# Pooling mixer on VectorE, another order of the first loads, and split last convolution groups in a two-layer encoder

## The chip, the cores and the metric

The kernel runs on all eight cores of one Trainium2 chip, one sequence of the batch on each; the cores exchange nothing. The time is that of the slowest core in device microseconds. A core has five instruction queues that run side by side and wait for each other through semaphores: TensorE (PE: matmuls into PSUM, eight banks of 128 x 512 fp32), VectorE (DVE), ScalarE (ACT), GpSimd (POOL, small arithmetic and the loads that cast fp32 to bf16) and SyncE (SP, the other loads, stores and transposes by DMA).

## What is computed

```python
def conformer_conv(a, gate, conv_w, conv_b, ln_g, ln_b):
    u = a * sigmoid(gate)
    u = depthwise_conv(u, conv_w, width=31) + conv_b
    return silu(layernorm(u, ln_g, ln_b))

def multiscale_pool(p, pool_w, pool_scale):   # 4 groups of 128 channels, windows 2, 4, 8, 16
    # window of offsets -w/2 .. w/2-1, clipped at the borders
    pooled = win_sum / count - y
    return einsum('bsgc,gcd->bsgd', pooled, pool_w) * pool_scale

def even_mixer(h, w_in, ...):
    z = h @ w_in                               # (B, S, 1536)
    a, gate, p = z[..., :512], z[..., 512:1024], z[..., 1024:]
    return concat([conformer_conv(a, gate, ...), multiscale_pool(p, ...)]) @ w_out

for l in range(2):
    h = rmsnorm(x, mix_norm_g[l])
    x = x + (even_mixer(h, ...) if l == 0 else odd_mixer(h, ...))
    h = rmsnorm(x, ffn_norm_g[l])
    x = x + (silu(h @ w_gate[l]) * (h @ w_up[l])) @ w_down[l]
return rmsnorm(x, final_norm_g)
```

The sequence has 4096 positions and 1024 channels, the feed-forward part 2816 inner ones. The change touches layer 0 (`even_mixer`) and the first quarter of the feed-forward after it. Layer 1 stays.

## The kernel before

The sequence is cut into 32 tiles of 128 positions, NT in the code. They aren't taken in natural order: a tile t below 16 holds, for 128 values of q, the positions 16 q + t of the first half, and t from 16 on the same of the second half (this is how x is laid out for the kernel). `BIG` is the resident buffer with 32 tiles of 8 x 128 bf16 columns; each tile has two halves of 4 x 128 with a dependency of its own (dB[t][0] and dB[t][1]). Each instruction waits for those that wrote what it reads and for those that still use what it overwrites; on its own queue it runs in program order.

**Opening and projections.** For each tile: a load of x (`n_load`, SP), square and sum on ACT with two small steps on POOL (`nrm.stat`), scaling by the norm and the gain vector on DVE (`nrm.scale`, L393), a transpose into BIG (by the PE with an identity matrix for tiles below 8, by DMA after), and then three projections of 8 matmuls over 512 columns. `p_proj` computes the pooling input p, evicts it on ACT and stores it into DRAM in natural order (pdr). `ag` computes gate and value (WG and WA of w_in), a sigmoid on ACT and their product on DVE into U; `ag_half` does this by halves of 256 columns for tiles 0 to 3. The weights come in five POOL transfers: WP whole, then WG and WA by halves; the loads of x2 to x5 wait until WP has landed, those of x6 on until the first half of WA has. Six PSUM banks are handed out in turn (k.nb = 6), since two hold the gain vector.

**Transposes of U and pooling.** U is transposed by 16 DMAs into UT, eight for each half of the sequence (`u_tr`). `pool_bank` reads p back from DRAM in natural order and multiplies it, per 128 positions, with banded 128 x 128 matrices that hold window sum, division and "minus the token", also for both neighbours: 32 banks with 376 matmuls in all, evicted by ACT and DVE in turn.

**Convolution.** For each of 16 groups of 32 channels and each half of the sequence (`conv`), one bias matmul and 12 of 128 columns; ACT evicts into z (L422). DVE makes the weights of a group (`wgen`, L824) into one of two buffers. In the last four groups `wfold` multiplies the pooling weights into w_out.

**Prologue and feed-forward.** Layer norm statistics of z (`ln_stat`, `ln_norm`), silu with a PE transpose (`ln_silu`), and output projection of tiles 0 to 7 (`op.mm`, two parts of 8 matmuls for the first two tiles) follow. Then `ffn` runs over four chunks c of eight tiles. In each, 22 steps j: `up` for two groups of four tiles (16 matmuls each), silu on ACT, product on DVE into gT (L510); between the steps a table places the output projection of the next eight tiles, in c = 0 the layer norm of the others too. The down phase (`s_mm`) goes through wd[0] to wd[21] for each tile, 44 matmuls. POOL loads the up weights four steps ahead (`W.fetch`, wgu; the load for step j + 4 waits until the PE is through with step j) and in c = 0 the down weights wd by the table wd_at:

```python
        wd_at = {j: [j] for j in range(6)}
        for n in range(6, NJ):
            wd_at.setdefault(6 + (2 * (n - 6)) // 3, []).append(n)
```

Of the kernel before, what the change touches and what calls it, by code (L numbers as in the profile page):

```python
# [229 lines left out]
def make_consts():  # L230
    c = {}
    wins = (2, 4, 8, 16)
    band = np.zeros((4, 5, 128, 128), dtype=np.float64)
    for g, w in enumerate(wins):
        half = w // 2
        for v, (tile, dt) in enumerate([(5, 0), (0, 0), (NT - 1, 0), (5, -1), (5, 1)]):
            for tl in range(128):
                t = tile * 128 + tl
                lo = min(max(t - half, 0), S - 1)
                hi = min(max(t + half - 1, 0), S - 1)  # L240
                cnt = hi - lo + 1
                for j in range(lo, hi + 1):
                    jt, jl = divmod(j, 128)
                    if jt == tile + dt:
                        band[g, v, jl, tl] += 1.0 / cnt
                if dt == 0:
                    band[g, v, tl, tl] -= 1.0
    band = band[:, :, :, NAT]
    c["band"] = runs(band.transpose(2, 0, 1, 3).astype(np.float32))
# [53 lines left out]
def build():  # L303
# [11 lines left out]
    with ExitStack() as es:  # L315
# [173 lines left out]
        def ffn(l, W, op, nrm, gfin, xr, src, src_dep, bg=None, pre_down3=None, bgd=None, wdt=None, wd_at=None, pro=None):  # L489
# [5 lines left out]
            for c in range(4):  # L495
# [100 lines left out]
                for j, tg in order:  # L596
# [835 lines left out]
```

How the kernel before makes its waits and increments, by code:

```python
    def wait(self, sem, val):  # L29
        k = id(sem)
        if self.seen.get(k, 0) >= val:
            return
        self.e.wait_ge(sem, val)
        self.seen[k] = val
# [1 line left out]
    def sig(self, ins):  # L36
        self.cnt += 1
        ins.then_inc(self.sem, 1)
        return (self.sem, self.cnt)
# [136 lines left out]
    def dma(self, q, pairs, reads=(), writes=(), addw=(), own=None, transpose=False):  # L176
        self._pre(q, reads, writes, addw)
        own = own or (list(writes) + list(addw))[0]
        key = (q.name, own.key)
        if key not in self.dmas:
            self.nsem += 1
            self.dmas[key] = [self.es.enter_context(self.nc.semaphore("ds%d" % self.nsem)), 0]
        s = self.dmas[key]
        for (o, i) in pairs:
            ins = q.e.dma_start(out=o, in_=i, transpose=True) if transpose else q.e.dma_start(out=o, in_=i)
            s[1] += 16
            ins.then_inc(s[0], 16)
        ev = (s[0], s[1])
        self._post(ev, reads, writes, addw)
        return ev
```

## Time and profile before

| | us |
|---|---|
| median of 3 runs | 2595.93 (2594.85 to 2596.8) |
| profiled execution, its own time | 2597.54 |
| its span on the slowest core, core 1 | 2596.1 |
| spans of the eight cores | 2591.2 to 2596.1 |
| TensorE busy | 2542.7 |
| VectorE busy | 837.4 |
| ScalarE busy | 628.6 |
| GpSimd busy | 404.3 |

The profile shows one execution on one core. Busy is the time in which an engine works on an instruction; matmuls overlap, so a mean of 379 ns for 512 columns stands for a new one every 216 ns. The granted clock is the share of 2.4 GHz that TensorE ran at. In a timeline, a row gives the start, the duration of a merged group, engine, line, operation, what it writes and reads, the count, and in brackets the idle time before it with what ended it. A DMA row on a queue (SPq, POOL) is the issue, not the transfer; "to landing" is the time from issue until the data are there.

### The profile page before, as it was taken

Reading aid. Unit: us, or ns where it says so; the run is one execution under the profiler, and the core shown is the slowest. Engines: PE = TensorE matmul, PEld = TensorE weight load, DVE = VectorE, ACT = ScalarE, POOL = GpSimd, SP = SyncE. Lnnn points to the kernel's source line nnn. Section 1 sums busy time; section 2 is a strip of 40 time slices with the busy share of each in tenths; the row PEclk is TensorE's granted clock in tenths of the full one; section 3 lists DMA queues with packets and bytes.
Section 4 is the critical chain, followed back from the end, with each engine's and each line's share of the span. In section 5 each row is a group of like instructions: output and inputs, shape, how many; then the busy total and the mean of one; then the engine's idle time right before and its main releaser. Section 6 shows DMA issues by size and latency. Waiting matters only on the chain.

```text
span 2596.1 us, 38890 instructions; the slowest of 8 cores (2591.2 to 2596.1 us)
## 1 busy us (share of the span) xinstructions
PE 2542.7 (98%) x12955; PEld 1205.2 (46%) x12955; DVE 837.4 (32%) x1280; ACT 628.6 (24%) x1094; POOL 404.3 (16%) x701
## 2 busy tenths in 40 slices
PE   6999899999999999999999999999999999999998
PEld 3447444444444444444444474444444444444443
DVE  3425543223222222212224674232222222222212
ACT  3434543132111111111133363211111111211111
POOL 1200232101110111011023531210111011101100
PEclk8999999999999999999999999999999999999999
DMA  8986599856763896456461467994476457634522
GB/s 175 230 168 127 139 150 186 145 159 123 132 132 133 137 165 138 134 78 89 127 140 35 109 121 156 163 160 112 106 132 121 117 118 126 126 108 100 80 43 98
DMA packets 318541, 333.52 MB, mean 128 GB/s; under 512 B 146432, under 2 KB 276368, under 8 KB 318224
## 3 DMA queue, kind: packets, MB, share of 16 engines
q0 software_dynamic: 122096, 118.40, 33.7%
q1 hardware_dynamic: 186608, 203.72, 28.2%
q10 hardware_dynamic: 9648, 8.92, 1.1%
q8 instruction: 113, 1.85, 0.3%
q14 instruction: 76, 0.62, 0.1%
HBM read 331.92 MB, written 83.89 MB: 160 GB/s over the span
## 4 chain that ended last, share of the span: by engine, by line
PE 95%; DMA 3%; issue 1%; DVE 1%; ACT 0%; POOL 0%; SPq 0%; DVEq 0%; ACTq 0%; POOLq 0%
PE ps L171 95%; DMA pdr<-pst 1%; DMA w_in<-ev_w_in 1%; DMA xin<-x 0%; DMA xr<-x 0%; DMA xres<-xr 0%; DMA BIG<-hb 0%; DVE vt L1178 0%; DVE bst L855 0%; DVE xr L484 0%; DVE A L424 0%; ACT pst L422 0%; DVE bst L1163 0%; ACT BIG L902 0%; POOL rs L373 0%
## 5 line engine op out<-in xcount | busy, mean ns | idle before, releaser
L171 PE MATMUL ps<-BIG,wgu 128*128 128x512 bf16 x5632 | 1226.0, 379 | 0.0
L171 PEld LDWEIGHTS ps<-BIG,wgu 128*128 128x128 bf16 x5632 | 550.5, 98 | 662.6 <-issue 0.3
L171 PE MATMUL ps<-wd,gT 128*128 128x512 bf16 x2816 | 609.1, 379 | 0.0
L510 DVE TENSOR_TENSOR gT<-tmp,ps 128x512 bf16<-128x512 f32 x352 | 241.8, 687 | 842.2 <-PE ps L171 814.5
L171 PEld LDWEIGHTS ps<-wd,gT 128*128 128x128 bf16 x2816 | 275.6, 98 | 332.2
L508 ACT ACTIVATE tmp<-ps 128x512 f32<-128x512 f32 x352 | 209.2, 594 | 777.0 <-PE ps L171 733.3
L171 PE MATMUL ps<-w_in,BIG 128*128 128x512 bf16 (+1 forms) x1344 | 289.7, 373 | 6.3 <-ACT pst L422 4.3
L185 POOL DMA_DIRECT2D wgu<-ffn_wgu x176 | 134.1, 762 | 852.6 <-PE ps L171 823.7
L171 PE MATMUL ps<-w_out,BIG 128*128 128x512 bf16 x1024 | 233.9, 382 | 3.6 <-ACT BIG L902 1.5
L387 ACT ACTIVATE hb<-xr 128x1024 bf16<-128x1024 f32 x80 | 84.5, 1057 | 552.7 <-DVE xr L533 275.0
L171 PEld LDWEIGHTS ps<-w_in,BIG 128*128 128x128 bf16 x1344 | 131.9, 99 | 151.2 <-issue 11.1
L371 POOL TENSOR_TENSOR ssb<-ssb,epsd 128x1 f32<-128x1 f32 x159 | 31.5, 198 | 1026.2 <-ACT hb L387 638.7
L533 DVE TENSOR_TENSOR xr<-xr,ps 128x1024 f32<-128x1024 f32 x63 | 77.0, 1221 | 311.8 <-PE ps L171 311.8
L171 PEld LDWEIGHTS ps<-w_out,BIG 128*128 128x128 bf16 x1024 | 100.2, 99 | 123.9 <-issue 8.1
L484 DVE TENSOR_TENSOR xr<-xr,ps 128x1024 f32<-128x1024 f32 x55 | 67.2, 1221 | 144.6 <-PE ps L171 139.8
L542 ACT ACTIVATE hb<-xr 128x1024 bf16<-128x1024 f32 x31 | 32.8, 1057 | 273.5 <-DVE xr L533 273.5
L373 POOL TENSOR_TENSOR ssb<-ssb,cst 128x1 f32<-128x1 f32 x159 | 88.2, 555 | 23.6 <-POOL ssb L371 1.1
L393 DVE SCALAR_TENSOR_TENSOR hb<-xr,ssb,gbc 128x1024 bf16<-128x1024 f32 x32 | 41.1, 1284 | 82.6 <-POOL ssb L373 82.6
L545 DVE SCALAR_TENSOR_TENSOR xr<-xr,ssb,gbc 128x1024 f32<-128x1024 f32 x31 | 39.8, 1284 | 81.8 <-POOL ssb L373 81.8
L393 DVE SCALAR_TENSOR_TENSOR hb<-xr,ssb,ps 128x1024 bf16<-128x1024 f32 x48 | 61.2, 1274 | 0.0
L171 PE MATMUL ps<-BIG,w_in 128*128 128x512 bf16 x256 | 60.5, 379 | 0.0
L717 DVE TENSOR_TENSOR U<-sg,ps 128x512 bf16<-128x512 f32 x28 | 19.2, 687 | 96.0 <-PE ps L171 46.5
(130 smaller groups left out, 1110.3 us busy)
## 6 DMA issues: line engine op xcount, KB each, us to landing
wgu<-ffn_wgu POOLq DMA_DIRECT2D x176, 512.0 KB, 6.5
xr<-xr SPq DMA_DIRECT2D x59, 512.0 KB, 4.0
xin<-x SPq DMA_DIRECT2D x32, 512.0 KB, 6.2
xr<-xres SPq DMA_DIRECT2D x32, 512.0 KB, 4.7
xnat<-xr SPq DMA_DIRECT2D x32, 512.0 KB, 3.4
out<-xr SPq DMA_DIRECT2D x31, 512.0 KB, 2.9
xr<-x SPq DMA_DIRECT2D x28, 512.0 KB, 5.9
xres<-xr SPq DMA_DIRECT2D x28, 512.0 KB, 4.1
```

The costliest lines, as they stand in the source:

```text
L171: ins = self.nc.tensor.matmul(o, lhsT=l, rhs=r, start=st, stop=sp)
L185: ins = q.e.dma_start(out=o, in_=i, transpose=True) if transpose else q.e.dma_start(out=o, in_=i)
L371: k.op(pool, lambda e: e.tensor_tensor(out=o, in0=i, in1=ec, op=ALU.add), reads=reads + [d_epsd, d_cst_], writes=[d])
L373: k.op(pool, lambda e: e.tensor_tensor(out=o, in0=o, in1=cst_[:, 0, 0:m], op=ALU.pow), writes=[d])
L387: k.op(act, lambda e: e.activation(out=h, in_=ap, func=AF.Square, accum_out=ssb[:, s, :]), reads=[dep], writes=[d_h, d_ss[s]])
L393: k.op(dve, lambda e: e.scalar_tensor_tensor(out=h, in0=ap, scalar=ssb[:, s, :], in1=self.gbc, op0=ALU.mult, op1=ALU.mult), reads=[dep, d_ ...
L484: k.op(dve, lambda e: e.tensor_tensor(out=x, in0=x, in1=ps[:, b:b + 2, :].rearrange("p b n -> p (b n)"), op=ALU.add), reads=[psd[b], psd[b ...
L508: k.op(act, lambda e: e.activation(out=tmp[:], in_=ps[:, bl[0], :], func=AF.Silu), reads=[psd[bl[0]]], writes=[d_tmp])
L510: k.op(dve, lambda e: e.tensor_tensor(out=gT[:, j, tg * 512:(tg + 1) * 512], in0=tmp[:], in1=ps[:, bl[1], :], op=ALU.mult), reads=[d_tmp, ...
L533: k.op(dve, lambda e: e.tensor_tensor(out=x, in0=x, in1=ps[:, b:b + 2, :].rearrange("p b n -> p (b n)"), op=ALU.add), reads=[psd[b], psd[b ...
L542: k.op(act, lambda e: e.activation(out=h, in_=x, func=AF.Square, accum_out=ssb[:, s, :]), reads=[d], writes=[d_h, d_ss[s]])
L545: k.op(dve, lambda e: e.scalar_tensor_tensor(out=x, in0=x, scalar=ssb[:, s, :], in1=gfin[0], op0=ALU.mult, op1=ALU.mult), reads=[d_ss[s]] ...
```

## The change

1. *Pooling.* p is no longer stored, reloaded and multiplied with banded matrices. `pq` computes it transposed (channels on partitions) for four tiles at a time, 32 matmuls of 512 columns, and evicts it on ACT into a free half of BIG. `pool_units` then makes the window sums on DVE in fp32 by doubling steps (offset 1, 2, 4, 8 for the four groups) and a last step that divides and subtracts, for each of two quarters of a half: 28 units for a half of the sequence. Those of the first half run beside tiles 17 to 29, two a tile, and two more after; those of the second half run in c = 0 of the feed-forward, one a step from j = 5 and three from 11 on. Small border steps use a table `pedge`. pq(6) and pq(7) come after the last `ag`.
2. *Opening.* x1 to x7 are loaded by POOL without a wait for the weights, between the halves of WG and WA; WP comes last. The gain vector comes as one row and is spread to PSUM by two fp32 matmuls. Tiles 0 to 3 are done as `gate` and `val` by halves. 12 and 3 x 5 warming matmuls instead of 26.
3. *Convolution.* Four weight buffers, eight PSUM banks; wfold in groups 8 to 11; groups 12 to 15 do half 0 of all four first, with `ln_stat` and `ln_norm` of tiles 0 to 3 between the halves 1. The load of w_out waits for the last transposes of U.
4. *Down weights.* The second half's sums lie where wd[0] to wd[5] belong, so these load in steps 19 to 21.

```diff
-        for i, hs in ((WP, (0, 1)), (WG, (0,)), (WA, (0,)), (WG, (1,)), (WA, (1,))):
...
-            k.dma(sp, [(x, T["x"][t])], reads=[] if t < 2 else d_w[WP] if t < 6 else [d_w[WA][0]], writes=[d])
...
+            gate = [] if t < 8 else [d_w[WA][1]] if t < 10 else d_w[WP]
+            k.dma(pool if t < 8 else sp, [(x, T["x"][t])], reads=gate, writes=[d])
...
+        def pq_mm(tq, g):
             b = k.banks(1)
...
+            ts = range(4 * tq, 4 * tq + 4)
+            k.mm([(ps[:, b, :], w_in[:, WP, kk, g * 128:(g + 1) * 128], BIG[:, 4 * tq:4 * tq + 4, kk, :], kk == 0,
+                   kk == 7) for kk in range(8)], reads=d_w[WP] + [x for t in ts for x in dB[t]], writes=[psd[b]])
+            return b
...
+                    def first(sl=sl, q0=q0, g=g, col=col):
+                        ja, qa = (1, q0) if col is not None else (0, q0 - 1)
+                        jb, qb = (66, q0 + 65) if sl == 0 else (65, 128)
+                        tt(S0[:, 0:15, ja:jb], X(0, 15, g, qa, qb), X(1, 16, g, qa, qb), ALU.add, dX(0, 16),
+                           writes=[dS0])
...
+                        def level(cur=cur, nxt=nxt, sh=sh):
+                            (a, da), (b_, db) = cur, nxt
+                            tt(b_[:, 0:16 - sh, :], a[:, 0:16 - sh, :], a[:, sh:16, :], ALU.add, [da], writes=[db])
+                            tt(b_[:, 16 - sh:16, 0:65], a[:, 16 - sh:16, 0:65], a[:, 0:sh, 1:66], ALU.add, [da],
+                               addw=[db])
...
+                            k.op(dve, lambda e: e.scalar_tensor_tensor(
+                                out=out_(o0, o1, q0, q0 + 64), in0=s_ap, scalar=1.0 / w, in1=X(o0, o1, g, q0, q0 + 64),
+                                op0=ALU.mult, op1=ALU.subtract), reads=[dS] + dX(o0, o1), addw=wr(o0, o1))
...
+            if 17 <= t < 30:
+                for fn in units[:2]:
+                    fn()
+                units = units[2:]
...
+        for i in range(13, 16):
+            conv(i, 0)
+        k.op(act, lambda e: e.activation(out=silw[:, 0:2], in_=silw[:, 0:2], func=AF.Silu), writes=[d_silw])
+        ln_stat(0)
+        conv(12, 1)
+        ln_stat(1)
+        conv(13, 1)
+        ln_norm(0)
+        conv(14, 1)
+        conv(15, 1)
+        ln_norm(1)
...
-        wd_at = {j: [j] for j in range(6)}
+        wd_at = {19 + n: [2 * n, 2 * n + 1] for n in range(3)}
```

The order on TensorE in the opening, before (w_in are projection weights, hb normalised tiles that are transposed):

```order
L171 MATMUL ps<-warm_54 128x512 x26
L171 MATMUL ps<-ident_53,hb_106 128x128 x16
L171 MATMUL ps<-w_in_60,BIG_43 128x512 x8
L171 MATMUL ps<-ident_53,hb_106 128x128 x8
L171 MATMUL ps<-w_in_60,BIG_43 128x512 x8
```

and after the change:

```order
L171 MATMUL ps<-warm_54 128x512 x12
L171 MATMUL ps<-grow_59,ones_12_60 128x512 x2
L171 MATMUL ps<-ident_53,hb_88 128x128 x8
L171 MATMUL ps<-warm_54 128x512 x5
L171 MATMUL ps<-ident_53,hb_88 128x128 x8
L171 MATMUL ps<-warm_54 128x512 x5
L171 MATMUL ps<-ident_53,hb_88 128x128 x8
L171 MATMUL ps<-warm_54 128x512 x5
L171 MATMUL ps<-w_in_63,BIG_43 128x256 x24
L171 MATMUL ps<-ident_53,hb_15_89 128x128 x8
L171 MATMUL ps<-w_in_63,BIG_43 128x256 x64
```

Three tiles are transposed before the first projection matmul, and this is one of a gate half.

GpSimd's queue at the end of the up phase of c = 0 (steps 16 to 21), before:

```order
L185 DMA wd_3980<-ffn_wd 128x2x512
L185 DMA wgu_3456<-ffn_wgu 128x4x512 x2
L371 TENSOR_TENSOR ssb_44<-ssb_44,epsd_49 128x1
L373 TENSOR_TENSOR ssb_44<-ssb_44,cst_3_45 128x1
L185 DMA wgu_3456<-ffn_wgu 128x4x512 x3
```

and after the change:

```order
L185 DMA wd_3488<-ffn_wd 128x2x512
L185 DMA wgu_2804<-ffn_wgu 128x4x512 x2
L357 TENSOR_TENSOR ssb_44<-ssb_44,epsd_49 128x1
L359 TENSOR_TENSOR ssb_44<-ssb_44,cst_3_45 128x1
L185 DMA wgu_2804<-ffn_wgu 128x4x512
L185 DMA wd_3488<-ffn_wd 128x2x512 x2
L185 DMA wgu_2804<-ffn_wgu 128x4x512
L185 DMA wd_3488<-ffn_wd 128x2x512 x2
L185 DMA wgu_2804<-ffn_wgu 128x4x512
L185 DMA wd_3488<-ffn_wd 128x2x512 x2
```

Six down weights stand behind the wgu loads of steps 19, 20 and 21.

VectorE beside tiles 27 to 29 of the projections after the change (psum_w are the sums, U the gating product); before, only the U rows and the scalings of x stood there:

```order
L379 SCALAR_TENSOR_TENSOR hb_88<-xin_51,ssb_44,ps 128x1024
L719 TENSOR_TENSOR U_99<-sg_97,ps 128x64x8
L753 TENSOR_TENSOR psum_w_1310<-psum_w_1310 128x924
L753 TENSOR_TENSOR psum_w_1310<-psum_w_1310 128x2x65
L753 TENSOR_TENSOR psum_w_1310<-psum_w_1310 128x792
L753 TENSOR_TENSOR psum_w_1310<-psum_w_1310 128x4x65
L719 TENSOR_TENSOR U_99<-sg_97,ps 128x64x8
L827 SCALAR_TENSOR_TENSOR BIG_43<-psum_w_1310,BIG_43 128x12x64
L827 SCALAR_TENSOR_TENSOR BIG_43<-psum_w_1310,BIG_43 128x4x64
L753 TENSOR_TENSOR psum_w_1310<-BIG_43 128x15x65
L753 TENSOR_TENSOR psum_w_1310<-BIG_43 128x64
```

Between two gating products stand two units, each of two large instructions or one large and small ones.

## Rows read from the trace of the kernel before

**Rows 1.** The page's busy time by engine: us, share, instructions.

```profile
PE 2542.7 (98%) x12955; PEld 1205.2 (46%) x12955; DVE 837.4 (32%) x1280; ACT 628.6 (24%) x1094; POOL 404.3 (16%) x701
```

**Rows 2.** Table by stage: stretch, length, busy by engine, granted clock, DMA share, GB/s.

```profile
17.00:50.00 33.00, 18.12 (x101) 8.87 (x102) 15.67 (x13) 10.97 (x20) 5.16 (x14) 0.76 1.10 244
...
208.00:231.00 23.00, 21.26 (x378) 20.95 (x375) 15.03 (x22) 9.56 (x16) 0.00 (x0) 1.00 0.82 145
...
269.50:286.50 17.00, 11.61 (x49) 4.66 (x48) 8.17 (x21) 10.37 (x19) 3.57 (x8) 0.80 0.04 16
...
312.30:498.00 185.70, 183.32 (x883) 84.01 (x881) 71.68 (x120) 62.41 (x105) 47.10 (x77) 1.00 0.99 170
```

**Rows 3.** Timeline of TensorE from the opening to the pooling matmuls.

```profile
17.74 3.57 PE L171 MATMUL ps<-w_in,BIG 128*128 128x512 bf16 x8 [1.92 <-DMA w_in<-ev_w_in]
29.48 1.01 PE L171 MATMUL ps<-ident,hb 128*128 128x128 bf16 x8 [8.16 <-DVE hb L393]
30.61 3.14 PE L171 MATMUL ps<-w_in,BIG 128*128 128x512 bf16 x8
...
76.64 131.39 PE L171 MATMUL ps<-w_in,BIG 128*128 128x512 bf16 x608 [1.42 <-ACT pst L422]
207.86 4.63 PE L171 MATMUL ps<-band,p_sb 128*128 128x128 bf16 x80
```

**Rows 4.** Groups by line and form: the pooling matmuls.

```profile
L171 PE MATMUL ps<-band,p_sb 128*128 128x128 bf16 x376 | 21.3, 219 | 1.7 <-DVE BIG L424 1.7
```

**Rows 5.** ScalarE squaring x2 and x9 (timeline); then w_in's issues and landings.

```profile
25.60 1.06 ACT L387 ACTIVATE hb<-xin 128x1024 bf16<-128x1024 f32 x1 [13.41 <-DMA xin<-x]
...
49.95 1.06 ACT L387 ACTIVATE hb<-xin 128x1024 bf16<-128x1024 f32 x1 [0.61 <-ACT pst L422]
...
L185 POOL DMA_DIRECT2D w_in<-ev_w_in x5: 903/918/928, 2.4 to 5.9; - x5
...
DMA to landing us min/median/max: 15.0/25.1/44.1
```

**Rows 6.** U's last transposes (timeline), their landing, and that of tiles' transposes.

```profile
209.72 15.20 SPq L185 DMA_TRANSPOSE UT<-U  x8
...
DMA to landing us min/median/max: 3.1/4.5/6.8
...
BIG<-hb SPq DMA_TRANSPOSE x24, 6.2
```

**Rows 7.** Groups by form on VectorE: total and mean ns of one, idle before.

```profile
L533 DVE TENSOR_TENSOR xr<-xr,ps 128x1024 f32<-128x1024 f32 x63 | 77.0, 1221 | 311.8 <-PE ps L171 311.8
...
L393 DVE SCALAR_TENSOR_TENSOR hb<-xr,ssb,gbc 128x1024 bf16<-128x1024 f32 x32 | 41.1, 1284 | 82.6 <-POOL ssb L373 82.6
...
L717 DVE TENSOR_TENSOR U<-sg,ps 128x512 bf16<-128x512 f32 x28 | 19.2, 687 | 96.0 <-PE ps L171 46.5 <-ACT hb L387 32.9 <-ACT sg L715 16.6
...
L867 DVE SCALAR_TENSOR_TENSOR rs<-mv,rs 128x2 f32<-128x2 f32 x8 | 1.2, 155 | 2.6 <-POOL rs L373 2.6
```

**Rows 8.** Step 21: GpSimd and TensorE (timelines); landings of the 22 wd loads.

```profile
498.89 0.74 POOL L185 DMA_DIRECT2D wgu<-ffn_wgu  x1 [6.31 <-PE ps L171]
...
498.03 27.14 PE L171 MATMUL ps<-wd,gT 128*128 128x512 bf16 x125
...
DMA to landing us min/median/max: 4.8/8.2/13.6
```

**Rows 9.** Timeline of all engines from the last convolution matmuls to the output projection.

```profile
268.93 0.59 PE L171 MATMUL ps<-w_out,pwT 128*128 128x512 bf16 x2
...
270.24 1.27 DVE L855 BATCH_NORM_STATS2 bst<-z 128x6 f32<-128x512 f32 x2
...
270.42 3.61 PE L171 MATMUL ps<-w_out,BIG 128*128 128x512 bf16 x16 [0.90 <-ACT w_out L422]
...
273.49 1.52 ACT L875 ACTIVATE vn<-z,rs 128x512 bf16<-128x512 f32 x2 [1.70 <-DVE rs L867]
...
280.01 6.43 PE L171 MATMUL ps<-w_out,BIG 128*128 128x512 bf16 x16 [1.54 <-ACT BIG L902]
```

More of the change, by code:

```diff
@@ L232, in make_consts @@
     wins = (2, 4, 8, 16)
-    band = np.zeros((4, 5, 128, 128), dtype=np.float64)
+    edge = np.zeros((4, 2, 8))
     for g, w in enumerate(wins):
         half = w // 2
[L236 to L249, printed above, removed]
+        for o in range(half):
+            edge[g, 0, o] = 1.0 / (o + half)
+        for n, o in enumerate(range(17 - half, 16)):
+            edge[g, 1, n] = 1.0 / (16 - o + half)
+    c["pedge"] = np.ascontiguousarray(np.broadcast_to(edge.reshape(1, 4, 2, 8), (128, 4, 2, 8))).astype(np.float32)
     c["ident"] = np.eye(128, dtype=np.float32)
@@ L430, in load_w_in, with load_w_out @@
             return w, d
-        def load_w_out(name, off):
+        def load_w_out(name, off, after=()):
             w, d = k.buf("w_out", off, [D], BF16, 8)
@@ new lines, in ptmp, with tr_in @@
+        def ptmp(off):
+            S, d = k.buf("psum_w", off, [16, 66], F32, 2)
+            ed, d_ed = k.buf("pedge", off + 8448, [4, 2, 8], F32)
+            su, d_su = k.buf("psub", off + 8704, [8], F32)
+            k.dma(sp, [(ed[:], T["pedge"])], writes=[d_ed])
+            return [(S[:, 0], d[0]), (S[:, 1], d[1])], ed, d_ed, su, d_su
+        def tr_in(t):
+            nrm.scale(t)
+            nrm.tr_pe(t, ident, d_ident, t % 2)
+        n_stat(0)
+        w_load(WA, 0)
+        n_stat(1)
@@ new lines, in build @@
+        tr_in(0)
+        warmup(5)
+        n_load(4)
+        n_stat(2)
+        tr_in(1)
+        warmup(5)
+        w_load(WG, 1)
+        n_stat(3)
+        tr_in(2)
+        warmup(5)
+        n_load(5)
+        w_load(WA, 1)
+        for t in range(3):
+            gate(t, 0)
+        tr_in(3)
+        n_load(6)
+        n_load(7)
+        val(0, 0)
+        val(1, 0)
+        gate(3, 0)
+        n_stat(4)
+        val(2, 0)
+        val(3, 0)
+        w_load(WP, 0)
+        w_load(WP, 1)
@@ new lines, in build @@
+        nrm.scale(4)
+        for t in range(3):
+            gate(t, 1)
+        nrm.tr_pe(4, ident, d_ident, 0)
+        gate(3, 1)
+        n_stat(5)
+        gate(4, 0)
+        val(4, 0)
+        n_load(8)
+        n_load(9)
+        nrm.scale(5)
+        for t in range(4):
+            val(t, 1)
+        nrm.tr_pe(5, ident, d_ident, 1)
+        gate(4, 1)
+        n_stat(6)
+        val(4, 1)
+        nrm.scale(6)
+        ag(5)
+        nrm.tr_pe(6, ident, d_ident, 0)
+        n_stat(7)
@@ L1036, in pre1, with pool_next, mid0 @@
             w1["w"], w1["d"] = load_w_in("od_w_in", 160 * KB)
+        pu = []
+        def pool_next(n):
+            for _ in range(n):
+                if pu:
+                    pu.pop(0)()
+        def mid0(c, j):
+            if c == 0 and j >= 11:
+                pool_next(1)
         def bg0(c, j):
```

373 lines of the change are left out of this document (218 added, 155 removed).

## The prediction

> **What bounds the kernel now.** I read the page's busy shares first: TensorE is busy for 2542.7 us, 98% of the span [rows 1]. So only two things can move the time by much: TensorE work that disappears, and the 50-odd us in which TensorE has nothing to do or runs at 1.2 GHz. The table by stage [rows 2] says where these lie. From 312.3 to 498 us (first up phase of the first feed-forward) TensorE is busy for all but 2.4 us of 185.7, at 1.00 of its 2.4 GHz. The loss sits in the opening (17 to 50 us: 18.12 busy of 33, granted clock 0.76) and between convolution and output projection (269.5 to 286.5 us: 11.61 busy of 17, clock 0.80). The stretch 208 to 231 us is full, but with the pooling matmuls that the change deletes. The last view is GpSimd's queue beside TensorE at the end of the up phase [rows 8], where the change adds something.
>
> **Opening.** Both kernels run the same projection work, by the code 32 tiles x 24 matmuls of 512 columns (halves counted as halves); from 76.64 us on 608 of them take 131.39 us, 0.216 us each [rows 3]. 768 x 0.216 is 166 us; projection ends at 207.9 us. So 42 us are not projection. The rows show why: the first eight matmuls start at 17.74, the next eight only at 30.61 us [rows 3], since x2 comes at 25.6 us [rows 5], behind the pooling weights (2 MB) for whose landing its load waits.
> In the new order x1 to x3 go first and gate and value weights come as 1 MB halves (fp32 in DRAM; the page shows the bf16 size), so TensorE can start on four tiles with 3 MB loaded and has enough to never stop again once the second gate half is there: x0 to x4, two gate halves, one value half, 5.5 MB. Arrival rate: the last w_in half lands at 50 us (issued at 5.9, longest landing 44.1), when the tenth tile, x9, is squared too at 49.95 [rows 5]; with the 0.5 MB of the gain that is 11.5 MB in 47 us after a start at 3 us, 0.245 MB/us. That gives 3 + 5.5/0.245 = 25.5 us. Before it, 8 half groups of 8 matmuls are done (8 x 0.9 us); left are 768 - 32 = 736 matmuls, 159 us, some 2 us of transposes, and I put 3 us for the low clock at the start and a short wait for the second value half. End at about 190 us against 207.9: **-18 us**. Bounds: -22 if the 3 us are not lost and the data come 1 us sooner; -12 if GpSimd, which now issues four of these loads only after the squares of the tiles before have come through its two small norm steps, issues each 1.5 us late.
> The gain row of the norm now comes as 4 KB and two matmuls instead of a 512 KB load and a 1.2 us VectorE pass; both are done long before the first gate weights land, so I cost it at nothing.
>
> **Pooling matmuls.** 376 recorded matmuls, 21.3 us busy, plus a 1.7 us wait [rows 4]: the stretch from 207.86 to 230.85 us, **-23 us**. Two things were hidden under it. The eight transposes of the second half of U are issued over 15.2 us from 209.72 and land 4.5 us later [rows 6], in all some 19 us after the last gating product. Now 64 deferred projection matmuls (pq(6), pq(7): 13.8 us) lie there, and convolution wants only the first transposed block at once; its evictions want all eight, but eight PSUM banks hold 8.7 us of it. 13.8 + 8.7 is 22.5, so 3 us are spare: 0 here, up to 3 us if transposes are slower. The stores and reloads of p through DRAM go too; no one waits for them any more.
>
> **Pooling on VectorE.** Prices from [rows 7]: 687 ns for 512 elements, 1221 for 1024, thus about 0.15 us + 1.04 ns an element; a scalar_tensor_tensor of 1024 is 1.28 us, and a two-element one 0.155. A half of the sequence is 28 units. First step (975 + 64 elements and two tiny ones): 1.65 us x 8; doubling step (two parts, about 1050 elements): 1.4 us x 12; final step: 1.5 us x 8, with 4 x 0.47 for borders: 44 us a half, 1.5 us a unit, 88 us in all, and 16 evictions of 0.69 us removed. Nothing here is on TensorE unless VectorE falls behind.
> First half: two units a tile from tile 17 to 29. VectorE then has 3.0 + 0.69 + 1.27 = 5.0 us a tile, TensorE 3.46, plus 6.9 at tiles 19 and 23 where pq runs. Over tiles 17 to 31 with pq(6) and pq(7) TensorE needs 79 us, VectorE 44 + 15 x 0.69 + 11 x 1.27 + 4.4 = 73. It fits in sum, but between tiles 24 and 29 VectorE gets 6.5 us behind, as much as six banks bear, and a tile's transpose (landing 6.2 us after its issue [rows 6]) has then hardly 3 us of slack. I take **+3 us**, bounds 0 and 8.
> Second half: one unit a step j from 5, three from 11 on. VectorE was busy for 71.68 of 185.7 us there [rows 2], so 44 us more fit. **+1 us** for gating products that come late, bounds 0 and 4.
> The Trainium skill, page "SBUF — State Buffer", section "SBUF: two separate sides", says that a VectorE instruction with two SBUF inputs and a GpSimd instruction that reads SBUF exclude each other for the whole instruction. By that rule each small GpSimd step of a tile's norm could wait up to one unit's instruction, about 1.1 us, twice a tile, which would use up the 3 us of slack; no row here shows such a pair, and the sum would end 5 us higher by it, still within the bound of 8.
>
> **End of the convolution.** Before, statistics of the first rows start only when all groups are done: from 268.93 TensorE has two last fold matmuls, 16 + 16 of output projection and four groups of small transposes, and is through at 286.44 [rows 9], the last 16 at half clock (6.43 us against 3.61). Now groups 12 to 15 do half 0 first, so 4.4 us of half 1 lie under the chain that [rows 9] shows: statistics 1.27 us from 270.24, and some 2 us later normalisation, 1.52 us from 273.49. Followed through with these durations, half 1 ends at 4.4, transposes at 6.3, first 16 at 9.9, second transposes 10.7, second 16 at 14.3 after the end of half 0. That is 9.9 us after the convolution; before it was 16.9, from 269.5: **-7 us**, bounds -5 and -9.
>
> **The new wait.** wd[0] to wd[5] lie where the second half's sums are kept, so their loads move from steps 0 to 5 to steps 19, 20 and 21, two each, and each pair stands behind a wgu load that waits for TensorE to finish its step. Step 21's wgu load is issued at 498.89 [rows 8], when the up phase is over; at its 0.74 us an issue wd[4] and wd[5] are issued at 499.6 and 500.4. But TensorE starts the down phase at 498.03 and wants wd[5] after five matmuls, at 499.1. A wd load lands in 4.8 us at least, 8.2 median, 13.6 at most [rows 8]. With 4.8 the wait is 6.5 us, with 13.6 it is 15. The queue holds 2 MB a step then, which at the rate above is over a step's 6.9 us, so I take near 9.5 and 1.5 more for the clock afterwards (a pause of 8.16 us at 21 us was followed by 8 matmuls in 3.14 us instead of 1.9 [rows 3]): **+11 us**, bounds 6.5 and 15. What is late next: nothing, the other 16 wd tiles are there.
> The Trainium skill, "DMA: Bandwidth & Descriptors", section "Anatomy of one DMA — SWDGE (gpsimd) path", gives a fit of 2.0 us plus bytes over 436 KB per us, an estimate of 3.2 us for 512 KB read. By that the wait would be 5 us and the total 6 us lower. The trace does not agree: its quickest is 4.8.
>
> **Sum.** -18 - 23 + 3 + 1 - 7 + 11 = -33 us. The profiled execution took 2597.54 us, 1.4 us over its span and 1.6 over the median 2595.93; the change lies inside the span, so I take it off the median: 2563 us.
>
> **Rivals.**
> *A. The opening gives little.* Twelve transfers in one queue, with small GpSimd norm steps between their issues, might start as slowly as the first weights did. For it: the first 2 MB took 15.0 us [rows 5]. Against: from 10 us on the queue is never empty. If projection ends at 205, the sum is -18: 2578 us.
> *B. Short landing.* Down weights land near 5 us and the opening takes its best bound: -33 - 4 - 4 = -41, and with no VectorE lag 2552 us.
> *C. VectorE becomes the bound: slower.* The instructions have short rows and strides that no row of before has. The first half leaves VectorE 79 - 29 = 50 us for 28 units, 1.8 us each; the second some 75 us, 2.7 each. At 3 us a unit the first half is 33 us late and the second 9: 2563 - 4 + 42, about 2601 us. It decides from 2.8 us a unit, nearly twice my price. Against it: all comparable rows go by element count.
> *D. Late transposes.* VectorE's lag makes tiles 26 to 31 late one after another: 12 us more, 2575 us.
>
> **Chances.** Forecast 0.67, A 0.13, B 0.10, C 0.04, D 0.06. Range: 2550 holds B's centre, 2579 holds A's and D's; about 2 in 10 stay out. A difference of 0.2% (5 us) is about what can be told from no change. Below 2591 lie all but C: faster 0.94, same 0.02, slower 0.04.
>
> **What would show it.** Opening: second gate half's first matmul near 26 us, last projection matmul near 190; if near 205, A. Pooling: no band matmuls, convolution starts right after the projections; units of 1.4 to 1.6 us, if 2.8, C. TensorE idle in front of projection matmuls between tiles 24 and 31, released by a transpose or a gating product, is the +3; over 10 us is D. Convolution tail: about 10 us from its last matmul to the end of the first 32 of output projection, with no group at half clock. Down phase: one pause in its first ten matmuls, released by the wd load, 8 to 10 us long; without it my reading of GpSimd's queue is wrong and 11 us come back.

## The result, and the profile after

The changed kernel is faster, but by less than half of what was forecast: its time stands to that of before as 0.9943, 95% interval 0.9926 to 0.996, which is -14.8 us (-10.4 to -19.2) where -33 was predicted; the medians lie 12 us apart. The runs lie between 2575.67 and 2585.76 us, median 2584.17, and both the 2563 us of the forecast and its range (up to 2579) miss that median. The profiled execution took 2575.67 us, its slowest core (core 4) 2573.9. Executions in which some cores ran at a granted clock of 0.81 for long stretches are left out here and below, except that the ratios of e5, e6 and e7 in the table of experiments still hold two, two and three of them.

One thing stands beside the time. Before, the eight cores of a run lay within some 5 us; now they lie 9 to 19 us apart, at mean clocks from 0.987 to 0.994, and the last one is core 4, 5, 3, 0 or 6, and 3 again.

The page's busy time, to be held against [rows 1]:

```profile
PE 2518.9 (98%) x12446; PEld 1188.9 (46%) x12600; DVE 895.5 (35%) x1454; ACT 619.6 (24%) x1083; POOL 413.2 (16%) x708
```

TensorE lost 24 us of work, VectorE gained 58. The table by stage of core 4 (columns as in [rows 2]), with stretches that fit this kernel: opening, projections, convolution, its tail, the up phase from 300 us on, first 15 us of the down phase:

```profile
17.00:50.00 33.00, 29.09 (x243) 21.57 (x245) 15.02 (x21) 14.57 (x28) 8.35 (x18) 1.00 0.99 196
50.00:193.00 143.00, 141.11 (x644) 64.11 (x656) 88.29 (x147) 51.61 (x98) 23.36 (x52) 1.00 0.79 155
193.00:239.00 46.00, 44.07 (x422) 29.64 (x424) 30.34 (x28) 22.95 (x41) 4.06 (x7) 0.81 0.49 92
239.00:256.00 17.00, 13.36 (x82) 6.89 (x85) 7.88 (x15) 14.98 (x27) 5.66 (x12) 1.00 0.52 137
300.00:461.00 161.00, 158.18 (x746) 72.29 (x753) 98.16 (x209) 54.58 (x93) 45.93 (x71) 1.00 0.92 160
461.00:476.00 15.00, 3.52 (x9) 0.96 (x9) 0.69 (x1) 0.00 (x0) 2.15 (x3) 0.64 1.07 166
```

The opening is dense (29.09 busy of 33, clock 1.00, against 18.12 and 0.76 in [rows 2]). Two rows are bad, and only one of them was foreseen: the convolution's clock is 0.81, and TensorE does next to nothing for 15 us when the down phase begins. Timeline of TensorE, core 4, opening to convolution:

```profile
19.28 2.78 PE L171 MATMUL ps<-w_in,BIG 128*128 128x256 bf16 x24
...
22.34 7.25 PE L171 MATMUL ps<-w_in,BIG 128*128 128x256 bf16 x64
...
178.64 13.98 PE L171 MATMUL ps<-BIG,w_in 128*128 128x512 bf16 x64
194.43 0.37 PE L171 MATMUL ps<-brow,onesr 1*128 1x512 bf16 x1 [1.82 <-ACT BIG L408]
...
197.34 0.60 PE L171 MATMUL ps<-brow,onesr 1*128 1x512 bf16 x1
197.88 1.46 PE L171 MATMUL ps<-Wc,UT 128*128 128x128 bf16 x12
```

The last projection matmul ends at 192.6 (207.9 in [rows 3]). Then TensorE waits 1.82 us: with six banks in the ring the first convolution group gets a bank that ScalarE is still emptying for pq(7). Every core has that wait. On core 0 the convolution behind it runs at full clock, a group of 12 in 0.84 us:

```profile
193.61 0.37 PE L171 MATMUL ps<-brow,onesr 1*128 1x512 bf16 x1 [1.82 <-ACT BIG L408]
193.92 0.84 PE L171 MATMUL ps<-Wc,UT 128*128 128x128 bf16 x12
```

On core 4 it is 1.46 us, that is 1.2 GHz, for 17.1 us by the records of the granted clock, and its convolution ends 8 us after core 0's. Two other cores (1 and 6) have 3.4 us of it, the other five none. Before, no core had any in this stage. The second bad row, TensorE and GpSimd's queue on core 4 at the end of the up phase:

```profile
461.68 0.38 PE L171 MATMUL ps<-wd,gT 128*128 128x512 bf16 x1
467.30 0.58 PE L171 MATMUL ps<-wd,gT 128*128 128x512 bf16 x1 [5.24 <-DMA wd<-ffn_wd]
468.90 0.59 PE L171 MATMUL ps<-wd,gT 128*128 128x512 bf16 x1 [1.01 <-DMA wd<-ffn_wd]
473.60 0.58 PE L171 MATMUL ps<-wd,gT 128*128 128x512 bf16 x1 [4.11 <-DMA wd<-ffn_wd]
475.24 25.07 PE L171 MATMUL ps<-wd,gT 128*128 128x512 bf16 x105 [1.06 <-DMA wd<-ffn_wd]
```

```profile
455.28 0.75 POOL L185 DMA_DIRECT2D wgu<-ffn_wgu  x1 [4.68 <-PE ps L171]
456.01 1.42 POOL L185 DMA_DIRECT2D wd<-ffn_wd  x2
462.18 0.74 POOL L185 DMA_DIRECT2D wgu<-ffn_wgu  x1 [4.75 <-PE ps L171]
462.91 1.42 POOL L185 DMA_DIRECT2D wd<-ffn_wd  x2
```

11.4 us in four waits, not one: for wd[2] to wd[5]. On the other cores the waits come to 11.2 to 16.3 us. The next views are the landings of the pairs issued at 456.0 and at 462.9:

```profile
DMA to landing us min/median/max: 11.2/11.6/12.1
```

```profile
DMA to landing us min/median/max: 10.5/11.0/11.5
```

The granted clock is at its lower level for 13.7 us on this core, from 465.3 to 479.0, and for 13.7 or 17.1 on the others. Most of this lies within the waits, where it costs next to nothing; the table by stage, core 4, first from the start of the low level to the last wait's end, then the rest of it:

```profile
465.30:475.20 9.90, 1.75 (x3) 0.31 (x3) 0.00 (x0) 0.00 (x0) 0.00 (x0) 0.50 1.09 163
475.20:479.00 3.80, 3.76 (x10) 1.39 (x11) 0.00 (x0) 0.00 (x0) 0.00 (x0) 0.51 0.19 39
```

The down phase of this quarter lasts 90.3 us (461.7 to 552.0), against 76.0 before (498.0 to 574.0): 11.4 us of waits and some 3 us of clock. On the other cores it lasts 89.8 to 95.7 us, and the part beyond waits is 2.8 to 4.2.

### The profile page after: what moved, and what is told of

Read it like the earlier page. It is cut to its first block, busy times and chain, and to the rows that moved or that the text cites. A ratio compares the mean times of both kernels' runs of the same rounds, so it can differ in the third digit from the quotient of the medians.

```text
span 2573.9 us, 38016 instructions; the slowest of 8 cores (2564.7 to 2573.9 us)
## 1 busy us (share of the span) xinstructions
PE 2518.9 (98%) x12446; PEld 1188.9 (46%) x12600; DVE 895.5 (35%) x1454; ACT 619.6 (24%) x1083; POOL 413.2 (16%) x708
## 4 chain that ended last, share of the span: by engine, by line
PE 95%; DVE 2%; issue 1%; DMA 1%; ACT 1%; POOL 0%; DVEq 0%; ACTq 0%; POOLq 0%
PE ps L171 95%; DMA wd<-ffn_wd 0%; DVE bst L998 0%; DMA xin<-x 0%; DVE hb L379 0%; ACT BIG L408 0%; DVE psum_w L753 0%; ACT BIG L1018 0%; DVE gT L496 0%; DVE BIG L410 0%; ACT tmp L494 0%; DVE xr L470 0%; ACT vn L1018 0%; ACT hb L373 0%; DVE vt L1350 0%
## 5 line engine op out<-in xcount | busy, mean ns | idle before, releaser
L171 PE MATMUL ps<-wd,gT 128*128 128x512 bf16 x2752 | 607.5, 380 | 14.8 <-DMA wd<-ffn_wd 11.4
L171 PE MATMUL ps<-w_in,BIG 128*128 128x512 bf16 (+1 forms) x1073 | 226.7, 363 | 6.6 <-ACT BIG L408 1.9
L171 PE MATMUL ps<-w_out,BIG 128*128 128x512 bf16 x968 | 219.7, 379 | 4.3 <-ACT BIG L408 1.4
L171 PEld LDWEIGHTS ps<-w_in,BIG 128*128 128x128 bf16 x1104 | 107.0, 98 | 116.3 <-issue 6.4
L171 PE MATMUL ps<-BIG,w_in 128*128 128x512 bf16 x512 | 116.7, 379 | 0.1
L171 PEld LDWEIGHTS ps<-BIG,w_in 128*128 128x128 bf16 x512 | 49.5, 98 | 56.7
L408 ACT ACTIVATE BIG<-ps 128x512 bf16<-128x512 f32 (+1 forms) x70 | 46.6, 709 | 86.6 <-PE ps L171 86.5
```

Of the source, the lines that this page charges most:

```text
L171: ins = self.nc.tensor.matmul(o, lhsT=l, rhs=r, start=st, stop=sp)
L408: k.op(act, lambda e: e.activation(out=o, in_=i, func=AF.Copy), reads=reads, writes=writes, addw=addw)
```

## Experiments

The theory after the first look, called P: the pause of TensorE ahead of the convolution lets the clock fall on some cores, and the convolution keeps it low for long. The rival, Q: the lost clock has another source. Times are set against the kernel before on the same chip; in us, a ratio is taken of 2596.

| run | median | ratio to before | 95% |
|---|---|---|---|
| changed kernel | 2584.2 | 0.9943 | 0.9926-0.9960 |
| e1 no pause | 2573.0 | 0.9909 | 0.9893-0.9925 |
| e4 before, with a pause | 2606.9 | 1.0044 | 1.0029-1.0058 |
| e5 = e1, wd last, 2 tiles | 2560.7 | 0.9896 | 0.9865-0.9927 |
| e6 = e1, no second half | 2552.2 | 0.9863 | 0.9829-0.9898 |
| e7 = e1, x on SyncE | 2580.1 | 0.9964 | 0.9937-0.9992 |
| e8 = e1, old tail | 2578.9 | 0.9933 | 0.9921-0.9945 |
| e13 = changed, plain copies | 2579.2 | 0.9936 | 0.9922-0.9950 |
| e14 = e13, pause filled | 2571.8 | 0.9907 | 0.9891-0.9923 |
| e15 = e13, e1, wd last, 3 tiles | 2553.7 | 0.9837 | 0.9823-0.9851 |
| e16 = e15, sums twice | 2603.0 | 1.0026 | 1.0015-1.0037 |
| e17 = e15, no first half | 2554.2 | 0.9842 | 0.9826-0.9857 |
| e18 = e15, pause in up phase | 2560.2 | 0.9861 | 0.9845-0.9876 |

For e5, e6 and e7 the text uses the medians. e6 leaves out the second half's pooling, e17 the first half's. e13 to e18 have plain DMAs in place of the transposing ones and so leave work out too: they are compared among themselves, and where one of them is set against another kernel the text says so. A form of the kernel that keeps the second half's sums elsewhere, so that wd[0] to wd[5] can come at steps 0 to 5, has no measured time: the place tried for them in SBUF was in use.

### The pause ahead of the convolution

e1, the changed kernel with eight banks two groups earlier:

```diff
+        k.nb = 8
         pq(6)
         pq(7)
```

> The changed kernel, with all eight PSUM banks already in the ring when the last two groups of pooling projections take theirs (before: six there, eight from the convolution on). The first convolution group then takes a bank that was emptied 4 projections earlier, so the wait of 1.82 us on ScalarE's eviction ahead of the convolution goes. Theory P (that pause lets the granted clock of some cores fall at the start of the convolution, whose matmuls of 128 columns then run at the lower level for 3 to 17 us): the pause is gone, no core shows the lower level inside the convolution, and the slowest core gains 1.8 plus 6 to 10, so 2574 to 2577. Rival Q (the clock is lost elsewhere): 1.8 us less, 2583, and the cores' spans stay some 20 us apart in a run.

8.8 us less than the changed kernel by the ratios (11 by the medians), and the cores of a run come within 4 to 7 us of each other again. In the profiled execution no core has the lower level inside the convolution; what is left on seven cores is one short drop (3.4 us) behind its last group, where TensorE waits for layer-norm rows. That is P's case, 1 us under the 2574 to 2577 that it named. e4 does the reverse to the kernel before:

```diff
+        pb = (k.bank_ptr - 1) % k.nb
+        for n in range(3):
+            k.op(act, lambda e: e.activation(out=pst[:, 0, :], in_=pst[:, 1, :], func=AF.Copy),
+                 reads=[psd[pb], d_pst[1]], writes=[d_pst[0]])
+        k.op(act, lambda e: e.activation(out=onesr[:], in_=onesr[:], func=AF.Copy), reads=[d_pst[0]],
+             writes=[d_onesr])
         z0, d_z0 = k.buf("z0", 64 * KB, [512], F32, 16)
```

> The kernel before, with a chain of four short ScalarE steps (some 2 us) between the last pooling matmul and the first convolution group. Theory P: the cores show the lower clock level inside the convolution, and the slowest core gets 2 + 6 to 10 us longer, 2604 to 2608. Rival Q: 2 us longer, 2598 to 2599, with no lower level in the convolution.

The pause came out as 3.09 us and the kernel 11.4 us longer, with the cores now 7 to 14 us apart. TensorE on core 5, first convolution groups:

```profile
231.42 0.58 PE L171 MATMUL ps<-brow,onesr 1*128 1x512 bf16 x1 [3.09 <-ACT onesr L929]
231.93 1.46 PE L171 MATMUL ps<-Wc,UT 128*128 128x128 bf16 x12
```

The stretch 240 to 256 us in the middle of the convolution, core 5, first of the kernel before, then of e4 (columns as in [rows 2]):

```profile
240.00:256.00 16.00, 15.20 (x181) 10.42 (x179) 11.73 (x8) 8.09 (x14) 0.00 (x0) 1.00 0.46 83
```

```profile
240.00:256.00 16.00, 16.00 (x113) 10.94 (x111) 7.62 (x5) 4.78 (x8) 0.00 (x0) 0.50 0.19 28
```

Clock 1.00 before, 0.50 with the pause, though TensorE is busy all of the 16 us. So a pause is enough to make the loss, in a kernel that didn't have it. Whether it is the standing still or the order of banks, e14 tells; e13 is its base.

```diff
-            ins = q.e.dma_start(out=o, in_=i, transpose=True) if transpose else q.e.dma_start(out=o, in_=i)
+            if transpose:
+                i = i.rearrange("p (a b) -> p a b", b=128)
+            ins = q.e.dma_start(out=o, in_=i)
```

> A base for three others: the changed kernel with each of its 136 transposing DMAs replaced by a plain DMA of the same bytes (work left out: tiles from 8 on, the values for the convolution and later rows stay untransposed, so the output is another). All matmuls, waits and other loads stay. Transposes land 4 to 7 us after issue in the changed kernel and are issued some tiles ahead, so the time should be that of the changed kernel, 2575 to 2587, with the same pause ahead of the convolution and the cores of a run 10 to 20 us apart. If it isn't, the transposes themselves cost something.

2579.2 us, the same pause, cores up to 15 us apart, one with 30.7 us at the lower level: a fair stand-in. In e14 TensorE gets something to do in the pause:

```diff
         pq(7)
+        k.mm([(ps[:, 6, :], ident[:], w_in[:, WG, kk, :], True, True) for kk in range(8)],
+             reads=d_w[WG] + [d_ident], writes=[psd[6]])
```

> The kernel of e13 (plain DMAs for the transposing ones) with 8 matmuls of 512 columns into an unused bank (1.7 us at full clock) between the last pooling projection and the convolution. The first convolution group starts as late as in e13, but TensorE doesn't stand still ahead of it. Theory P (the standing still lets the clock fall): no core shows the lower level for long in the convolution and the slowest core gets 8 to 12 us shorter than in e13. If it was the bank or the order that mattered in e1: within 2 us of e13.

TensorE on core 2, first of e13, then of e14:

```profile
194.42 0.37 PE L171 MATMUL ps<-brow,onesr 1*128 1x512 bf16 x1 [1.82 <-ACT BIG L410]
...
197.35 0.60 PE L171 MATMUL ps<-brow,onesr 1*128 1x512 bf16 x1
```

```profile
191.92 1.89 PE L171 MATMUL ps<-w_in,ident 128*128 128x512 bf16 x8
193.90 0.37 PE L171 MATMUL ps<-brow,onesr 1*128 1x512 bf16 x1
```

The convolution starts no earlier than on an average core of e13, and yet the kernel is 7.5 us shorter, with no lower level inside the convolution on any core of the profiled execution. Eight useless matmuls pay. The ring has six banks in both, so it is the standing still and not the order of banks. e18 asks whether the place matters (its ScalarE copies run twice, after block 12 of the up phase):

```diff
                     up(j, tg)
+                    if (l, c, j, tg) == (0, 0, 12, 0):
+                        for _ in range(2):
+                            ev = k.op(act, lambda e: e.activation(out=tmp[:], in_=tmp[:], func=AF.Copy),
+                                      reads=[d_tmp], writes=[d_tmp])
+                        pe.wait(*ev)
```

> The kernel of e15 with a pause of TensorE of some 2 us in the middle of the up phase of the first quarter (after block 12), where matmuls of 512 columns stand on both sides: two ScalarE copies of 512 columns that the next matmul waits for. Theory P in its wide form (a pause of 2 us costs the clock wherever it stands): 2 us for the pause plus 5 or more, and low levels of 3 to 17 us behind it as ahead of e1 in the convolution, so 7 to 12 us above e15. In its narrow form (it costs so much only ahead of the convolution's matmuls of 128 columns and their waits): 2 to 4 us above e15.

The pause came out longer than meant. TensorE on core 0, and the table's next 20 us:

```profile
378.76 4.95 PE L171 MATMUL ps<-BIG,wgu 128*128 128x512 bf16 x16 [4.80 <-ACT tmp L608]
```

```profile
380.00:400.00 20.00, 20.00 (x91) 8.92 (x90) 12.01 (x22) 3.84 (x7) 5.16 (x7) 0.96 0.73 133
```

4.8 us of pause cost 6.2 us in all by the ratios; the clock was low for 3.4 or 6.8 us on every core, and the cores stayed within 2.5 us. Neither form's number was for so long a pause. Read by the excess over it, that is the narrow form: 1.4 us by the ratios (1.5 to 3 by the length of the up phase) behind a pause of 4.8 here, against 7 or 8 on the slowest core behind one of 1.8 or 3.1 ahead of the convolution. What of the convolution keeps the clock low (128 columns a matmul, its bias matmul on one row) wasn't taken apart.

### The late down weights

e5, on top of e1, sums the first two tiles of the down phase in another order (`s_part(n, js)` runs tile n's matmuls over the blocks js):

```diff
                 def s_mm(i):
+                    if c == 0 and l == 0 and i < 2:
+                        if i == 0:
+                            for n in range(2):
+                                bk[n] = k.banks(2)
+                                s_part(n, JA)
+                        st[i][2] = bk[i]
+                        s_part(i, JB)
+                        return
...
+                JA, JB = list(range(6, 21)), [0, 1, 2, 3, 4, 5, 21]
```

> The version of e1, with the first two tiles of the down phase (of the first quarter alone) summed in another order: hidden blocks 6 to 20 of both tiles first (60 matmuls, some 13 us), then blocks 0 to 5 and 21. The down weights 0 to 5 are fetched as late as in the changed kernel, but they are needed 13 us later. If the wait for them is a cost of its own: the 11.4 us and the some 7 us of lower clock behind it go, so 18 us below e1, 2555; with the wait gone but the lower clock kept 2562. If the wait only takes the place of another one (evictions, the first residual load): 2567 to 2571.

12 us below e1, where 18 were expected with the whole wait gone. TensorE on core 2:

```profile
453.70 13.98 PE L171 MATMUL ps<-wd,gT 128*128 128x512 bf16 x64
471.12 0.59 PE L171 MATMUL ps<-wd,gT 128*128 128x512 bf16 x1 [3.43 <-DMA wd<-ffn_wd]
472.63 27.55 PE L171 MATMUL ps<-wd,gT 128*128 128x512 bf16 x117 [0.93 <-DMA wd<-ffn_wd]
```

Here 4.4 us of wait are left (none to 5.4 on the other cores), since wd[4] lands 17 us after the down phase began. e15 covers three tiles (`i < 3`, `range(3)`) and has no wait at all.

> The kernel of e13 with the banks of e1 and the first three tiles of the down phase (90 matmuls, some 19 us) summed ahead of the late down weights, instead of two in e5. In e5 the wait was still 4.3 + 1.1 us, because the weights landed 18 to 19.5 us after the down phase began. If that rest and the short drops of the clock behind it are all that keeps e5 9 us above e6: the wait is under 1 us, the cores of a run lie within 5 us of each other, and the time is that of e6, 2551 to 2555. If those 9 us are the price of the second half's pooling on VectorE: 2558 to 2562.

2553.7 us, cores within 2 to 4 us, and a down phase of 75.8 to 76.0 us on every core. By the ratios e1 to e15 is 18.7 us, but these two differ in their DMAs as well. Inside one kind, e14 to e15 is 18.2 us, of which the eight matmuls of e14 are some 1.9: 16.3. In e1's trace the last core (core 1) loses 20.0 us in this down phase, 15.5 of them waiting. So the late loads with the clock behind them cost 16 to 19 us. e6 takes away the cause itself (`pu.clear()` for the second half's steps, and the six loads back at steps 0 to 5):

> The version of e1 without the second half's pooling steps (work left out: the second half of the sequence goes unpooled into the output projection), and with the down weights fetched at steps 0 to 5 as in the kernel before. Against e5 it prices the 28 pooling steps beside the up phase. The prediction's second-half term is 1 us (0 to 4): so e6 is 0 to 4 us below e5. A rival, that VectorE sets the up phase: e6 is 10 us or more below e5.

e6 is 9 us better than e5, and little of that is VectorE's price: e15, with all its pooling steps, is only 1.5 us longer than e6 (another kind of DMA again). Some of it is there, though. In e15 every core waits twice in the up phase for late layer-norm rows, 2.4 to 2.6 us with what follows, and in e6 none does. TensorE's waits on core 4 of e15 from 270 to 460 us (e6 has no row there):

```profile
PE ps L171 <- ACT vn L1039: 1.9, 2, 1.2
PE ps L171 <- PE ps L171: 0.6, 2, 0.4
```

From the end of the convolution to the start of the down phase e15 takes 223.6 us on the mean of the cores, e6 221.3. So of e5's 9 us some 7 were the rest of the wait and its clock (its down phase lasts 83.0 us on core 2), and some 2 the second half's pooling.

### VectorE's room

e17 sets `units = []` for the first half:

> The kernel of e15 without the first half's pooling steps (work left out: the first half of the sequence goes unpooled into the output projection). The prediction's term for these steps beside the projections is +3 (0 to 8), through late norm steps of tiles 24 to 29; the trace of the changed kernel shows no wait there. By the trace e17 is within 1 us of e15 and its convolution starts where that of e15 does (192.05 on core 0); by the prediction it is 3 us below.

No gain (0.9842 against 0.9837); its convolution starts at 191.79 on core 0, that of e15 at 192.05. The first half's steps are free at their price, the second half's cost the 2 us above. The price doubled:

```diff
             k.op(dve, lambda e: e.tensor_tensor(out=o, in0=a, in1=b_, op=op), reads=reads, writes=writes, addw=addw)
+            if op == ALU.add:
+                k.op(dve, lambda e: e.tensor_tensor(out=o, in0=a, in1=b_, op=op), reads=reads,
+                     writes=list(writes) + list(addw))
```

> The kernel of e15 with each addition of the pooling steps (first sums and levels, both halves) done twice: 30 us more on VectorE in each half (8 steps of 1.65 and 12 of 1.4), 2.6 us per step on average instead of 1.5. The prediction says that VectorE sets the time from 2.8 us per step on: 0 to 8 us above e15. If VectorE had no room at all: 60 us above. If it has much more room than the prediction counted: within 2 us of e15.

49 us longer, of 60 added; 0 to 8 were expected. The convolution starts 24.7 us late (216.75 against 192.05 on core 0) and the down phase 49.6 us (501.17 against 451.60): each half takes 30 us more of VectorE and gives 25 us to the time. TensorE's waits on core 0 from 150 to 500 us, in all, times, longest:

```profile
PE ps L171 <- DVE U L739: 14.7, 6, 3.1
PE ps L171 <- ACT vn L1041: 8.3, 4, 4.4
PE ps L171 <- DVE gT L498: 7.3, 5, 3.2
```

Part of each 25 us is the clock that falls in these pauses: core 0 is at the lower level for 10.2 us before the convolution and for 13.7 us in the up phase, which is at most 5 and 7 us. So there was room for 5 to 10 us in the first half and for 5 to 12 in the second.

### The opening's queue and the tail

e7 puts x1 to x7 back on SyncE (`k.dma(sp, ...)` in `n_load`), still without a wait:

> The version of e1 with the loads of x of tiles 1 to 7 on SyncE's queue, still ungated, in place of the one queue that they share with the weights. If the order on one queue is what shortens the opening (prediction's first term, -18, of which -15.3 came): tiles 4 to 7 (2 MB, some 11 us of the chip's share per core) then run beside the first weight halves, the first gate matmul comes 3 to 8 us later and the kernel gets 4 to 11 us longer. Rival: only the ungated start and the finer halves matter, and the time stays within 2 us of e1.

7 us longer than e1. The first gate matmul on core 0, e1 and then e7:

```profile
18.31 2.78 PE L171 MATMUL ps<-w_in,BIG 128*128 128x256 bf16 x24
```

```profile
23.23 5.19 PE L171 MATMUL ps<-w_in,BIG 128*128 128x256 bf16 x24 [3.89 <-DMA w_in<-ev_w_in]
```

So about half of what the opening gained is the order on one queue. e8 runs all 16 convolution groups in pairs, folds in the last four again, and has `ln_stat` behind them:

> The version of e1 with the convolution's groups in pairs to the end, as in the kernel before, and the first layer-norm steps behind them. The prediction's term for the split tail is -7 (-5 to -9): so e8 is 5 to 9 us above e1. A rival, that the lead is given back at the next wait on VectorE or on the layer-norm rows: 0 to 3 us above.

6.2 us longer by the ratios. TensorE on core 0, the first output projections of e8 and then of e1:

```profile
233.94 1.29 PE L171 MATMUL ps<-ident,vn 128*128 128x128 bf16 x8 [5.34 <-ACT vn L1019]
...
240.20 3.62 PE L171 MATMUL ps<-w_out,BIG 128*128 128x512 bf16 x16
```

```profile
236.18 3.62 PE L171 MATMUL ps<-w_out,BIG 128*128 128x512 bf16 x16
```

## Why the prediction was wrong

**Opening, -18: -15.3.** The second gate half didn't hold it up at 25.5: TensorE starts at 19.3 us and never stops for a weight. It loses the rest to four small waits of 0.4 to 1.6 us for norm steps and evictions up to 51 us; the 3 us in the sum were meant for a low clock and a weight. Within its bounds.

**Pooling matmuls, -23, and convolution "right after the projections, 0 here, up to 3".** The matmuls went. This is the step that failed. It asked when transposes would be ready and counted eight banks. But the banks are eight only from the convolution on, and the first group waits for the eviction of the group before: 1.8 us, inside the "up to 3". What it cost was 8.8 us, with the clock (changed kernel against e1). The prediction priced low clock behind the down weights and thought of none here, though the mechanism is the same. The kernel before ran into the convolution from dense pooling matmuls, so nothing in its rows warned of it, except that the change took away exactly what stood there.

**VectorE, +3 and +1: 0 and some 2.** The price was right; three of its groups, by form (total, mean ns), to be held against 0.15 us + 1.04 ns an element from [rows 7]:

```profile
L753 DVE TENSOR_TENSOR psum_w<-BIG 128x975 f32<-128x975 bf16 x12 | 14.0, 1169 | 0.1
...
L753 DVE TENSOR_TENSOR psum_w<-psum_w 128x924 f32<-128x924 f32 x12 | 13.4, 1116 | 0.4
...
L827 DVE SCALAR_TENSOR_TENSOR BIG<-psum_w,BIG 128x512 bf16<-128x512 f32 x8 | 5.2, 687 | 0.2
```

All steps together are some 87 us, 1.6 a step. The estimated lag of 6.5 us between tiles 24 and 29 never reached TensorE. In the second half the delay came through layer-norm rows and not through gating products, inside the bound of 4. But the room behind it was misjudged. For the first half the prediction had 50 us for 28 steps, so 6 to spare: e16 shows 5 to 10. For the second it had 75 us for steps of 44, so 31 to spare, and e16 shows 5 to 12. Idle time over a stretch is no room: from block 11 on three steps fall to one block, which with two gating products is some 6 us of TensorE's 6.9. Rival C "decides from 2.8 us a unit" should have read 1.7 to 2.0, an estimate from e16, and at 2.6 us it had already eaten the gain and more (1.0026 against 0.9837). The kernel was nearer to that rival than its 0.04 said.

The rule of the Trainium skill, page "SBUF — State Buffer", section "SBUF: two separate sides", that a VectorE instruction with two SBUF inputs and a GpSimd instruction that reads SBUF exclude each other, was weighed in the prediction at 5 us: e17 removes all of the first half's VectorE steps beside the norms and gains nothing, so no run here shows a price of it.

**End of the convolution, -7: -6.2.** On core 0, conv's last matmul ends at 230.4:

```profile
231.81 0.38 PE L171 MATMUL ps<-ident,vn 128*128 128x128 bf16 x4 [1.42 <-ACT vn L1018]
...
232.73 3.62 PE L171 MATMUL ps<-w_out,BIG 128*128 128x512 bf16 x16
236.18 0.61 PE L171 MATMUL ps<-ident,vn 128*128 128x128 bf16 x8
236.69 3.61 PE L171 MATMUL ps<-w_out,BIG 128*128 128x512 bf16 x16
```

9.9 us to 240.3, to the tenth what was followed through, and 10.0 on core 4. That all of it came so close is in part luck: in e1 most cores take 11.5 us, with a short drop of the clock right behind the last group.

**The new wait, +11: 16 to 19.** This is the term that was mis-sized. The wait itself, 9.5 in the sum, is 11.4 us on core 4 of the changed kernel, up to 16.3 on others (core 3, whose four late loads took 15.5 to 17.0 us to land, above the 13.6 of the prediction's bound) and 15.5 on the last core of e1. The reading of GpSimd's queue held: wd[4] and wd[5] are issued when the up phase is over, and wd[5] lands 11.5 us later on core 4. That the pair of the block before is late too, 11.2 and 12.1 us, splits the pause in four and adds nothing, since wd[5] comes last anyway. For the clock 1.5 us was taken, scaled from one pause in the opening; it is 2.8 to 4.2 us in the changed kernel and up to 4.5 in e1.
The Trainium skill, page "TensorE: Matmul & The Clock Gate", section "HAM oscillation — how this bites in real kernels", says that a wait for a DMA ahead of a group of matmuls makes the group start at the lower clock, and that the penalty is half of the time spent there. The trace agrees with the first: the matmul of the group behind the waits starts at a granted clock of 0.50. With the second it agrees if only the time is counted in which TensorE works: 5.5 of the 13.7 us on core 4, half of which is 2.8, against some 3 measured.

**The sum.** -15.3 - 23 + 8.8 + 0 + 2 - 6.2 + 16.3 to 18.7 = -17.4 to -15, for a measured -14.8 (-10.4 to -19.2); each difference of two ratios is itself uncertain by some 4 to 6 us. Of the 18 us by which the forecast missed, the clock and the wait ahead of the convolution are 8.8, the late down weights 5 to 8, the opening 2.7, the second half's pooling 1 and the tail 0.8; the first half's pooling gives 3 back. In the profiled execution, the fastest one, the stages can be followed on the slowest core, from core 1 before to core 4 after: projections -15.3, pooling matmuls -23.0, the new pause +1.8, convolution +5.9 (44.2 us, where e1 takes 36.8 and the kernel before 38.3), from there to the up phase -6.2, up phase +0.4, down phase +14.3, the rest -0.1: -22.2 us, which is the difference of the two spans. Its shares of both mis-sized terms are smaller than those of the median. Rival A's 2578 us was nearer, for a reason it didn't have. The best kernel measured that does all the work is e5, 2560.7 us by the median of its three counted runs: two small edits on the changed kernel, 35 us below before. The three-tile form was timed only with the plain DMAs (e15), so its 2553.7 us is not shown for the full kernel.

## What to carry to other kernels

When a change removes dense TensorE work, look at what that work was standing between: a wait of 2 us that it covered cost 9 here, and since the time is that of the slowest of eight cores, it showed in the median although most cores lost nothing. Price a new wait as the wait on the core where the data land last, plus half of the time that TensorE works at the lower clock, and look for a place to fill it or for an order of the sum that puts late operands last. Test the room of an engine by doubling the work on it: the idle time of a stretch overstated it here threefold to sixfold.

## What was not expected of the hardware

- The same pause of 1.82 us left the clock at 1.00 on five cores of a run, lowered it for 3.4 us on two and for 17.1 us on one; in e13 one core had 30.7 us. The clock then stayed at 0.50 although TensorE was busy for 12.00 of 12 us (200 to 212 us, core 2 of e13). In the up phase (e18), 4.8 us of pause lowered it for 3.4 or 6.8 us on all eight alike.
- Eight matmuls of 512 columns in the pause (e14) kept it at full speed through the convolution on all eight cores.
- The same four late loads took 10.5 to 12.1 us to land on core 4 and 15.5 to 17.0 us on core 3 of one execution.
